# Sparse attention in a one-core decoder step: the value product turned around, the softmax's division moved ahead of the turning

### Which function is being tuned?

```python
def sparse_attend(q, k_sel, v_sel, valid):
    B, Q, H, DH = q.shape
    G = k_sel.shape[3]
    qg = q.astype(F32).reshape(B, Q, G, H // G, DH)
    s = jnp.einsum('bqgrd,bqkgd->bqgrk', qg, k_sel.astype(F32)) * (DH ** -0.5)
    s = jnp.where(valid[:, :, None, None, :], s, -jnp.inf)
    p = jax.nn.softmax(s, axis=-1)
    o = jnp.einsum('bqgrk,bqkgd->bqgrd', p, v_sel.astype(F32))
    return o.reshape(B, Q, H * DH).astype(q.dtype)
...
    o_attn = lax.map(attend_block, (blocks(q), blocks(qi), blocks(wi), starts))
...
    m = jnp.concatenate([o_attn, o_r], axis=-1) @ w_out
```

### Which lines change?

The value product is formed channel by token: 64 columns of V are the weights, the turned probabilities of 128 tokens are streamed, and two heads go to the two halves of the output's 128 partitions, in pairs (`pv_pair`). PSUM banks 2 and 3 take turns by block. The probabilities are divided by their row sum on VectorE ahead of their turning, step by step (`normalise`), so that the row division and the turning of the output are gone, and `out_rows` copies the product's bank to the projection's input. PT has four buffers, two of them in the weight ring's slot 3. The loads of the output projection's weights come in another order, and that into slot 3 waits for the last value product.

```diff
-        PT = TMP[:, 2048:4096].rearrange("p (u c) -> p u c", c=1024)
-        OTOK = AUX[:, 0:1024].rearrange("p (u c) -> p u c", c=512)
+        PT = [TMP[:, 2048 + 1024 * i:3072 + 1024 * i] for i in range(2)] + [RING[:, 3, 1024 * i:1024 * i + 1024] for i in range(2)]
...
             def turn_probs(i):
                 b, _ = STEPS[i]
-                pe.wait_ge(at_exp, i + 1)
+                pe.wait_ge(at_sc, i + 1)
...
-            def pv(i):
-                b, h = STEPS[i]
-                pe.wait_ge(at_ptc, i + 1)
-                if h == 0 and i:
-                    pe.wait_ge(at_on, i // H)
+            def pv_pair(q):
+                b, h = STEPS[2 * q]
+                bi = q // 4
+                pe.wait_ge(at_ptc, 2 * q + 2)
+                if q % 4 == 0 and bi >= 2:
+                    pe.wait_ge(at_otc, bi - 1)
+                c = P + HD * (h // 4)
                 for j in range(b + 1):
-                    c = P + HD * (h // 4)
-                    last = M(PS[:, 2, HD * h:HD * h + HD], PT[:, i % 2, P * j:P * j + P], KV[:, j, c:c + HD],
-                             start=j == 0, stop=j == b)
+                    for e in range(2):
+                        last = M(PS[64 * e:64 * e + 64, 2 + bi % 2, P * (q % 4):P * (q % 4) + P], KV[:, j, c:c + HD],
+                                 PT[(2 * q + e) % 4][:, P * j:P * j + P], start=j == 0, stop=j == b)
                 last.then_inc(at_pv, 1)
-
-            def turn_out_rows(bi):
-                pe.wait_ge(at_on, bi + 1)
-                if bi:
-                    pe.wait_ge(at_otc, bi)
-                for j in range(4):
-                    last = T(PS[:, 3, P * j:P * j + P], OTOK[:, bi % 2, P * j:P * j + P], IDENT[:, :])
-                last.then_inc(at_ott, 1)
             qk_pair(0)
             for i in range(64):
                 turn_probs(i)
-                if i:
-                    pv(i - 1)
+                if i % 2 == 0 and i:
+                    pv_pair(i // 2 - 1)
                 if i % 2 == 0 and i + 2 < 64:
                     qk_pair(i // 2 + 1)
-                if i >= H and i % H == 2:
-                    turn_out_rows(i // H - 1)
-            pv(63)
-            turn_out_rows(7)
+            pv_pair(31)
...
             def expo(i):
                 b, h = STEPS[i]
                 act.wait_ge(at_sm, i + 1)
-                if h == 0 and i >= 2 * H:
-                    act.wait_ge(at_on, i // H - 1)
+                if i >= 2 * H:
+                    act.wait_ge(at_sc, i - 2 * H + 1)
...
-                if i >= 2:
-                    act.wait_ge(at_pv, i - 1)
-                A(PT[:, i % 2, 0:n], PS[:, 0:2, :].rearrange("p u c -> p (u c)")[:, 0:n], ACT.Copy).then_inc(at_ptc, 1)
+                if i >= 4:
+                    act.wait_ge(at_pv, i // 2 - 1)
+                A(PT[i % 4][:, 0:n], PS[:, 0:2, :].rearrange("p u c -> p (u c)")[:, 0:n], ACT.Copy).then_inc(at_ptc, 1)
...
-            def normalise(bi):
-                dve.wait_ge(at_pv, H * (bi + 1))
-                dve.wait_ge(at_exp, H * (bi + 1))
-                if bi >= 2:
-                    dve.wait_ge(at_ott, bi - 1)
-                link(V.reciprocal(RSUM, SUMS[:, bi % 2, :]))
-                V.tensor_tensor(OTOK[:, bi % 2, :].rearrange("p (h d) -> p h d", d=HD),
-                                PS[:, 2, :].rearrange("p (h d) -> p h d", d=HD),
-                                RSUM.unsqueeze(2).to_broadcast([P, H, HD]), ALU.mult).then_inc(at_on, 1)
+            def normalise(i):
+                n = P * (STEPS[i][0] + 1)
+                dve.wait_ge(at_exp, i + 1)
+                r = RSUM[:, i % 2:i % 2 + 1]
+                link(V.reciprocal(r, SUMS[:, (i // H) % 2, i % H:i % H + 1]))
+                s = SM[:, i % 2, 0:n]
+                V.tensor_scalar(s, s, r, None, ALU.mult).then_inc(at_sc, 1)
+            biggest(0)
             for i in range(64):
-                biggest(i)
-                if i and i % H == 0:
-                    normalise(i // H - 1)
+                if i + 1 < 64:
+                    biggest(i + 1)
+                normalise(i)
                 if i % H == 4 and BLK - 4 >= STEPS[i][0] - 3 >= FIRST_TOPK:
                     keep_top(STEPS[i][0] - 3)
-            normalise(7)
...
+                elif m == 15:
+                    sp.wait_ge(at_pv, 32)
...
-                    for m in range(2, len(MIX)):
+                    for m in [*range(2, 14), 16, 17, 14, 15]:
                         mix(m)
```

### What does the profiler show before the change?

How to read it: one execution, slowest core, us unless ns; L and a number is a source line. 1 busy time by engine, 2 the same in 40 slices (tenths; PEclk the granted TensorE clock), 3 DMA queues, 4 the chain that set the end, 5 groups by cost and what they waited for, 6 DMA issues and landing times.

```text
span 3018.4 us, 42478 instructions
## 1 busy us (share of the span) xinstructions
PE 2725.2 (90%) x17013; PEld 2440.3 (81%) x17013; DVE 1599.4 (53%) x3027; ACT 653.5 (22%) x1497; POOL 552.0 (18%) x534
## 2 busy tenths in 40 slices
PE   7999999999999799997996688398799999999996
PEld 7999999999987478875765566255799999999996
DVE  5654565365421878866668232413555455446543
ACT  1110221022011656410110344101221022102112
POOL 4321231133010111000000300212222132122300
PEclk9999999999999999988996787589899999999998
DMA  6473464346421233100100010101356246524632
GB/s 169 121 180 78 112 160 122 96 112 169 114 85 43 49 102 91 43 1 1 29 1 5 25 56 1 42 1 42 80 134 157 77 130 160 132 75 128 155 98 74
DMA packets 444179, 260.63 MB, mean 86 GB/s; under 512 B 8968, under 2 KB 436120, under 8 KB 443984
## 3 DMA queue, kind: packets, MB, share of 16 engines
q1 hardware_dynamic: 435712, 234.22, 29.5%
q0 software_dynamic: 8272, 23.70, 2.8%
HBM read 251.07 MB, written 6.81 MB: 85 GB/s over the span
## 4 chain that ended last, share of the span: by engine, by line
PE 63%; DVE 17%; issue 14%; ACT 3%; POOL 1%; SPq 1%; DMA 1%; DVEq 0%; POOLq 0%; ACTq 0%
PE ps L1531 22%; PE ps L1595 18%; PE ps L527 7%; PE ps L818 4%; PE ps L532 4%; DVE big L1870 3%; PE ps L651 2%; PE ps L592 2%; DVE big L1873 1%; DVE down_weights L1046 1%; PE ps L692 1%; PE ps L694 1%; DVE weight_ring L1887 1%; PE ps L583 1%; ACT acts L1713 1%
## 5 line engine op out<-in xcount | busy, mean ns | idle before, releaser
L1531 PE MATMUL ps<-aux,big 128*128 128x172 f32 x2112 | 339.5, 315 | 37.1 <-ACT big L1726 35.7
L1887 DVE TENSOR_TENSOR weight_ring<-ps,big 128x172 f32<-128x172 f32 x396 | 123.8, 331 | 440.9 <-ACT big L1726 393.3
L1531 PEld LDWEIGHTS ps<-aux,big 128*128 128x128 f32 x2112 | 320.7, 194 | 44.6 <-ACT big L1726 40.7
L1531 PE MATMUL ps<-acts,weight_ring 128*128 128x172 f32 x2112 | 333.2, 311 | 22.4 <-DVE weight_ring L1891 20.3
L1531 PEld LDWEIGHTS ps<-acts,weight_ring 128*128 128x128 f32 x2112 | 311.2, 190 | 37.1 <-issue 36.7
L1531 PE MATMUL ps<-weight_ring 128*128 128x172 f32 x2112 | 329.7, 309 | 0.0
L1531 PEld LDWEIGHTS ps<-weight_ring 128*128 128x128 f32 x2112 | 314.2, 190 | 0.0
L1595 PE MATMUL ps<-big 128*128 128x172 f32 x1584 | 238.8, 309 | 0.0
L527 PE MATMUL ps<-acts,weight_ring 128*128 128x344 f32 x768 | 238.2, 467 | 0.0
L1595 PEld LDWEIGHTS ps<-big 128*128 128x128 f32 x1584 | 233.1, 190 | 0.0
L2031 POOL TENSOR_TENSOR big<-weight_ring 128x512 f32<-128x512 f32 x66 | 83.8, 1269 | 726.6 <-PE ps L1531 702.9
(11 more groups left out here) (335 smaller groups left out, 3932.1 us busy)
## 6 DMA issues: line engine op xcount, KB each, us to landing
weight_ring<-ffn_wg SPq DMA_DIRECT2D x132, 512.0 KB, 5.3
weight_ring<-ffn_wu SPq DMA_DIRECT2D x132, 512.0 KB, 7.0
down_weights<-ffn_wd SPq DMA_DIRECT2D x24, 1408.0 KB, 11.6
weight_ring<-ffn_wd SPq DMA_DIRECT2D x24, 1408.0 KB, 9.8
weight_ring<-w_in SPq DMA_DIRECT2D x9, 1024.0 KB, 5.3
weight_ring<-w_in SPq DMA_DIRECT2D x8, 512.0 KB, 7.2
weight_ring<-w_out SPq DMA_DIRECT2D x4, 1024.0 KB, 11.7
out_y_prompt<-weight_ring SPq DMA_DIRECT2D x8, 512.0 KB, 2.6
```

The source lines that it names most:

```text
L1531: last = M(PS[:, 3 * m + bank, 0:QW], lhs[:, i, :], rhs[:, i, :], start=begin and i == 0, stop=end and i == KH - 1, skip_group_check=True)
L1887: V.tensor_tensor((CG, CU)[m][:, (out, i)[m], :], PS[:, 3 * m + bank, 0:QW], ST[:, m, part, :], ALU.add)\
```

### What were the times without the change?

| | |
|---|---|
| time, median of 3 runs | 2991.72 us (2990.32 to 2992.75) |
| the profiled execution | 3020.13 us, span 3018.4 us |
| PE busy | 2725.2 us (90%) |
| DVE busy | 1599.4 us (53%) |
| ACT busy | 653.5 us (22%) |
| POOL busy | 552.0 us (18%) |
| mean granted clock of TensorE | 0.934 |
| attention | about 1660 to 1895 us from the span's start |

### Faster or slower?

Change in run time: +2.5%.

The changed kernel takes 3065.57 us (median, 3063.1 to 3072.08) against 2991.02 us of the kernel before on the same chip: 1.0253 times, 95% interval 1.0235 to 1.0271, or 74.6 us more. The profiled execution took 3067.36 us. The profiled execution of before (3020.13 us) took 29 us longer than its timed median, so a second trace, further down, is the better measure of before.

What follows compares the result with a forecast made beforehand. TensorE was taken to set the pace in the prompt's attention. Waits plus 83, product minus 45, turns and stalls minus 8 gave plus 30; with 27 for the clock, plus 57: 3047 us, 3012 to 3085 in 8 of 10 cases.

Steps and rivals of the forecast that it cites:

- The taking of turns: Attention: TensorE and VectorE alternate, so every step's maximum and division lie in TensorE's path.
- 83 - 45 - 8 + 27: Attention stage: plus 83 us waiting, minus 45 value product, minus 8 output turns and stalls, plus 27 lower clock.
- The waits: TensorE in attention: 113 us waiting for maxima, divisions, handovers and top-k masks where 30 were, plus 83.
- The clock: Attention: granted clock falls from about 0.8 to 0.65, so the 120 us of products left grow by some 27.
- the forecast's reason: Attention clock: a TensorE busy for half the time is granted less, 0.71 at 26.09 of 40 us against 0.96 at 32.44.
- The saving: Value product: 70 to 80 ns with 128 columns, from 89.5 to about 45 us; output turns and division stalls give about 8.
- The other side: Attention: clock near 0.95, 40 ns half-width passes, products down some 85 us against 83 waiting, kernel 2983 us; faster 0.08.

### Why the prediction came out on the right side, and short

The forecast was slower, 3047 us within 3012 to 3085; measured were 3065.57 us. The forecast growth was 56 us, the measured one 74.6.

**The main cause** is the order of VectorE's work. It divides the probabilities of an odd step only after it has made the maximum of the next pair's even step, which needs logits that TensorE has just formed. Ahead of an even step's division it makes the maximum of the odd step behind it, which needs the buffer that the last odd turning frees. TensorE and VectorE so take turns. With nothing changed but this order (odd step: division first, then the next maximum) the kernel took 2991.82 us, 1.0022 times the kernel before instead of 1.0253. This brought back a part of the waits (66.9 instead of 110.2 us) and a part of the clock (0.80 over the stage instead of 0.67). The taking of turns held as it was forecast: in the changed kernel's timeline both turnings of a pair wait 2.3 us, each for the division.

**The terms.** TensorE's time in the attention stage can be read from one row for each kernel, from 1656.8 us to the copy of the last block's output. In order: the kernel before with only the order of some weight loads changed (2986.92 us, which stands for the kernel before); the changed kernel; the changed kernel without any division; the changed kernel with idle products put into its waits; and the kernel before with the division alone moved ahead of the turning.

```profile
core 0: us, PE busy (x) PEld busy (x) DVE busy (x) ACT busy (x) POOL busy (x), PEclk, DMA share, GB/s
1656.80:1870.16 213.36, 170.53 (x1093) 133.75 (x1094) 78.73 (x234) 94.44 (x200) 29.53 (x31) 0.85 0.07 20
...
1656.80:1949.42 292.62, 179.90 (x1060) 119.04 (x1061) 112.53 (x350) 101.29 (x201) 33.78 (x31) 0.67 0.04 11
...
1656.80:1859.85 203.05, 140.93 (x1060) 94.11 (x1061) 71.51 (x218) 93.37 (x200) 29.52 (x31) 0.85 0.05 15
...
1656.80:1921.30 264.50, 184.64 (x1276) 127.89 (x1277) 110.75 (x347) 100.80 (x200) 31.98 (x30) 0.80 0.04 12
...
1656.80:1955.13 298.33, 238.17 (x1093) 188.84 (x1094) 116.53 (x355) 100.84 (x200) 31.54 (x30) 0.61 0.07 21
```

Where one group's last pass overlaps the next group's first, groups by line count that time twice, and these rows count it once (170.5 us in the first row, where the groups' sum is 185.9). From the first row to the second the idle time grew from 42.8 to 112.7 us, plus 70, and the busy time from 170.5 to 179.9 us, plus 9. Together that is 79 us, and the two traces differ by 78.9 us (3065.4 and 2986.5), so nothing is left over. The timed growth is 74.6 because the kernel before itself took 2991.02 us in the rounds of the changed kernel and 2986.27 us in those of the experiments. The plus 9 is a saving of 30 (first to third row, both granted 0.85) and a loss of 39 from the third row to the second, where the passes are the same and the clock is 0.67; this is put down to the clock, up to some 2 us for passes that overlap less. So the forecast 83 - 45 - 8 + 27 stands against 70 - 30 + 39.

**The waits: 83 forecast, 70 measured.** Forecast were 113 us where 30 had been. Measured were 110.2 us where the kernel of the first row had 41.3 (plus 69 by these waits, plus 70 as idle time). The new wait was sized right, the old one too small: in the profiled execution of the kernel before, which was 29 us slower than the timed ones, it was 32.5 us by the same rows, probably because its slower passes covered a part.

**The clock: 27 forecast, 39 measured.** With idle products put into its waits the kernel took 3036.2 us (1.0155 times the kernel before instead of 1.0253), and turning, product and logits took 156.1 us instead of 183.6. So 27.5 us of the clock's part are shown by experiment; the rest is read from the rows. That these 27.5 us equal the forecast is luck: the filler lifted the clock of the stage to 0.80 only, and the forecast raised 120 us of work by 23%, where there were 140.9 us and they grew by 28%. The Trainium skill ("TensorE: Matmul & The Clock Gate", section "Part 1: The HAM clock gate") says that activity is what releases the throttle; the trace with the filler agrees, with 0.91 granted in two stretches where it had been 0.70 and 0.80. But the forecast's reason, that a TensorE busy for less of the time is granted less, does not hold in the rows: the first and the last are both busy for 80% of the stage and were granted 0.85 and 0.61, and the third was granted 0.85 at 69%.

**The saving: the step that failed.** Forecast were 45 us from the product (from 89.5 to about 45, by 70 to 80 ns a pass) and 8 from the output turns and stalls. At the same granted clock TensorE's whole work in the stage fell by 30 us, and the product from 78.5 to 50.1 us, 28 instead of 45. Two sizes were off. The 89.5 us held slow passes; undisturbed the product took 78.5 us, 136 ns a pass. And the turned pass cost 50.1 / 576 = 87 ns. In a stretch granted 0.96 the kernel before took 119 ns for an old pass (first two lines: 14 of them, the value product of one head), and without any division a turned pass took 62 ns (last two lines: 28, for two heads); a stretch granted 1.00 gave the same 1.75 us.

```profile
1721.72 1.64 PEld L732 LDWEIGHTS ps<-big,weight_ring 128*128 128x128 f32 x14
1721.83 1.67 PE L732 MATMUL ps<-big,weight_ring 128*128 128x64 f32 x14
...
1722.72 1.51 PEld L733 LDWEIGHTS ps<-weight_ring,big 128*64 128x64 f32 x28 [0.17 <-issue]
1722.72 1.75 PE L733 MATMUL ps<-weight_ring,big 128*64 128x128 f32 x28
```

The Trainium skill ("TensorEngine Tiling (Array Packing)", section "Theoretical Speedup") gives up to 2 times for a dimension of 64 or less; with 119 against 62 ns for as many passes a head the traces agree. The weight loads fell alike, from 117 to 54 ns each, so the traces do not tell how much of it is the packing and how much the shorter loads. In the changed kernel many passes ran at the lower clock, 28 in 3.26 us or 116 ns, and the product took 64.2 us there.

**Whether the other parts of the change matter.** The load order alone gave 1.0001 times the time. The division ahead of the turning alone, in this order and with the product as before, gave 3061.45 us, 1.0245 times: the whole loss comes without the turned product, though here it is 17 us of waits and 68 of busy time at a lower clock. Without any division the changed kernel took 2981.16 us, 0.998 times. The turned product with all that it frees is thus worth 5 us in this loop. Of the 30 us of work that it saves, some 20 go into waits (its trace is 8.6 us shorter than that of the first row): with value products behind every second turning only, TensorE waits 61.7 us where it waited 41.3.

**The other side.** The forecast's way to a faster kernel, a clock near 0.95 and passes of 40 ns, failed in both: 0.67 to 0.80 for most of the stage, and 62 ns at best.

### What carries over to other kernels?

When work of the bottleneck is made cheaper by giving another engine work ahead of it, follow the program order of that engine first: the place of one 0.7 us instruction, behind or ahead of a maximum that depends on the bottleneck's latest output, was worth 2.3% of the kernel here, and in the better place all 64 divisions together cost 10.7 us (2991.82 against 2981.16 us without any). Work that is taken from TensorE may have been what hid a wait: write down what stands between two dependent instructions after the change. And price passes from rows at the same granted clock, else a saving and a clock loss are counted into each other.

### What did the runs show of the hardware that had not been expected?

Adding passes to TensorE made the kernel 28 us faster (3036.2 us), because the passes lay in waits that were there anyway and the clock went up (0.80 over the stage instead of 0.67).

Neither the idle time nor the busy share alone tells the clock. With the division moved into the kernel before and nothing else, TensorE waited 58.7 us and was granted 0.54 in two stretches in which it was busy for 33.13 and 35.15 of 40 us. In the changed kernel with the odd step's division ahead of the maximum it waited 66.9 us, was busy for less of the time and was granted more:

```profile
1697.00:1737.00 40.00, 26.55 (x211) 19.66 (x211) 23.18 (x53) 18.44 (x29) 3.08 (x4) 0.87 0.02 7
1737.00:1777.00 40.00, 28.27 (x230) 20.29 (x230) 21.80 (x58) 17.46 (x31) 0.00 (x0) 0.88 0.08 27
```

Part of the high busy share is the low clock itself, which stretches the passes. What made the clock fall in the one and not in the other was not tried and stays open.

One execution of the kernel before, its profiled one, spent most of the stretch of the gathers with the starts of TensorE's instructions 0.7 to 2.1 us apart, 77 passes in 45 us, where the kernel with only the load order changed had 188; it was 29 us slower than its timed runs. What delayed the instructions stays open.
